# RWKV scan: where in a slot ScalarE and VectorE empty the fill banks

## The diff under test

In VectorE's and in ScalarE's loop over the slots, the two lines that empty the fill banks of the slot before move up from the end of the slot. They now stand directly behind the stage copies, ahead of the closing, the preparation and the sample step. No instruction is added or left out, and TensorE's program is as it was.

```diff
@@ VectorE
             for tile in (old, new):
                 if tile:
                     vector_rwkv_stage(led, m, V_, *tile)
+            fill(late)
+            late = PLAN.get(s, ())
             if post:
                 vector_rwkv_post(led, m, V_, *post)
             if prep:
                 vector_rwkv_prep(led, m, V_, *prep)
             if step is not None:
                 vector_few(led, m, V_, step)
-            fill(late)
-            late = PLAN.get(s, ())
```

## What the kernel has to compute

```python
z = h @ W['w_in_ab']                       # projection; its columns give r, k, v
zs = za + W['rwkv_mu'] * (za_prev - za)    # mix with the token before
decay = jnp.exp(-DECAY_SCALE * jax.nn.sigmoid(W['rwkv_w0'] + jnp.tanh(dw) @ W['rwkv_w_up']))
a = jax.nn.sigmoid(W['rwkv_a0'] + da @ W['rwkv_a_up'])
def step(S, inp):
    sa = jnp.einsum('bhvk,bhk->bhv', S, kk_t)
    S = (S * w_t[:, :, None, :]
         - sa[..., None] * (kk_t * a_t)[:, :, None, :]
         + v_t[..., None] * k_t[:, :, None, :])
    return S, jnp.einsum('bhvk,bhk->bhv', S, r_t)
mod = cond @ W['w_ada'][layer] + W['b_ada'][layer]   # also computed in strips during the scan
```

## Baseline

| what | value |
|---|---|
| median of three runs | 2360.28 us |
| the profiled execution's own time | 2340.18 us |
| its span, slowest core | 2338.2 us |
| TensorE matmul busy | 2142.9 us, 92% |
| VectorE busy | 1182.1 us, 51% |
| ScalarE busy | 704.7 us, 30% |
| TensorE busy in 300 to 350 us | 47.66 of 50 us |
| TensorE busy in 600 to 650 us | 40.16 of 50 us |
| ScalarE copies of modulation strips in 250 to 740 us | 32, 0.37 us each, the first at 263.7, the last turned at 728.5 us |
| matmuls of the chain that ended last | 69% of the span in one group of all matmuls |

### One profiled run, no edit

The page is one execution under the profiler, slowest core; times in us unless marked ns, Lnnn a source line. Parts: engine busy times, 40 slices in busy tenths (PEclk is TensorE's granted clock), DMA queues, the critical chain, the costliest instruction groups (busy, mean ns, idle before and its releaser), DMA issues.

```text
span 2338.2 us, 45854 instructions; the slowest of 8 cores (2323.7 to 2338.2 us)
## 1 busy us (share of the span) xinstructions
PE 2142.9 (92%) x19695; PEld 1861.7 (80%) x19695; DVE 1182.1 (51%) x2249; ACT 704.7 (30%) x1297; POOL 73.5 (3%) x133
## 2 busy tenths in 40 slices
PE   6899899898888987799999999999999999999887
PEld 4556666666566876598999999999999898778887
DVE  4236655566644977435644554455445853442412
ACT  5434443454434223313211111111121422342100
POOL 1000000000000200000000000000000000111000
PEclk8899999999878989899999999999999999999998
DMA  9210301204222220030111111111111023325685
GB/s 297 77 37 21 108 13 53 86 20 129 95 94 81 65 91 20 19 118 28 54 55 37 37 55 55 37 37 55 55 37 45 28 73 103 97 91 172 200 241 155
DMA packets 150381, 185.11 MB, mean 79 GB/s; under 512 B 4494, under 2 KB 139061, under 8 KB 149924
## 3 DMA queue, kind: packets, MB, share of 16 engines
q1 hardware_dynamic: 142712, 162.06, 22.0%
q0 software_dynamic: 6576, 19.48, 2.8%
q10 hardware_dynamic: 892, 0.65, 0.1%
HBM read 176.02 MB, written 6.14 MB: 78 GB/s over the span
## 4 chain that ended last, share of the span: by engine, by line
PE 72%; DVE 13%; issue 8%; ACT 5%; ACTq 1%; DMA 0%; POOL 0%; DVEq 0%; POOLq 0%
PE banks L976 69%; DVE x_buffer L1937 3%; PE banks L980 3%; DVE work L1931 2%; DVE mix_buffer L1931 2%; DVE w_lo L1931 2%; ACT work L2873 1%; DVE work L1937 1%; ACT L2873 1%; ACT x_buffer L2873 1%; DVE h_buffer L1937 1%; DVE h_buffer L1931 1%; ACTq L2886 1%; ACT mix_buffer L2876 0%; DVE work L1940 0%
## 5 line engine op out<-in xcount | busy, mean ns | idle before, releaser
L1937 DVE SCALAR_TENSOR_TENSOR x_buffer<-banks,modT,x_buffer 128x684 f32<-128x684 f32 (+2 forms) x408 | 234.4, 575 | 136.2 <-PE banks L976 124.7
L1931 DVE TENSOR_TENSOR work<-work 128x64 f32<-128x64 f32 (+7 forms) x210 | 113.1, 539 | 311.4 <-ACT work L2873 305.7
L976 PE MATMUL banks<-h_hi,w_hi 128*128 128x342 f32 (+1 forms) x1152 | 246.5, 322 | 8.5 <-DVE h_lo L1937 5.6
L976 PE MATMUL banks<-h_hi,w_lo 128*128 128x342 f32 (+1 forms) x1152 | 245.7, 321 | 0.0
L976 PE MATMUL banks<-h_lo,w_hi 128*128 128x342 f32 (+1 forms) x1152 | 245.7, 321 | 0.0
L976 PE MATMUL banks<-h_buffer,weight_ring 128*128 128x342 f32 (+1 forms) x672 | 229.3, 475 | 13.8 <-ACT h_buffer L2873 9.8
L976 PEld LDWEIGHTS banks<-h_hi,w_hi 128*128 128x128 f32 x1152 | 194.2, 189 | 12.3 <-issue 8.5
L2873 ACT ACTIVATE work<-banks 128x256 f32<-128x256 f32 (+5 forms) x134 | 65.8, 491 | 442.0 <-PE banks L976 438.8
L976 PEld LDWEIGHTS banks<-h_hi,w_lo 128*128 128x128 f32 x1152 | 194.9, 189 | 0.0
L976 PEld LDWEIGHTS banks<-h_lo,w_hi 128*128 128x128 f32 x1152 | 194.6, 189 | 0.0
L976 PEld LDWEIGHTS banks<-h_buffer,weight_ring 128*128 128x128 f32 x672 | 121.8, 194 | 77.3 <-issue 27.4
(11 more groups left out here) (315 smaller groups left out, 3134.8 us busy)
## 6 DMA issues: line engine op xcount, KB each, us to landing
weight_ring<-in_w_ada SPq DMA_DIRECT2D x48, 1024.0 KB, 5.5
weight_ring<-in_w_up SPq DMA_DIRECT2D x32, 1024.0 KB, 5.4
weight_ring<-in_w_down SPq DMA_DIRECT2D x32, 1024.0 KB, 5.1
weight_ring<-in_diff_w_qkv SPq DMA_DIRECT2D x12, 1024.0 KB, 5.7
weight_ring<-in_w_out SPq DMA_DIRECT2D x8, 1024.0 KB, 6.7
weight_ring<-in_w_in_ab SPq DMA_DIRECT2D x12, 512.0 KB, 5.9
x_spill<-x_buffer SPq DMA_DIRECT2D x1, 4112.0 KB, 24.7
x_buffer<-x_spill SPq DMA_DIRECT2D x1, 4112.0 KB, 13.8
```

What stands on the lines that cost most here:

```text
L976: return nc.tensor.matmul(out, lhsT, rhs, start=start, stop=stop)
L1931: do(v.tensor_tensor(out, x, y, op), *steps)
L1937: do(v.scalar_tensor_tensor(out=out, in0=x, scalar=s, in1=y, op0=o1, op1=o2), *steps)
```

## A guess before measuring

The prediction took TensorE to bound the scan, with only its waits for VectorE and ScalarE movable. Gains of 5 (scalings), 4 (strips) and 2 us (first pair), less 5 us of cost, gave 6 us off: 2354 us, between 2343 and 2364 us.

## Timing with the edit

The kernel needs nearly the same time, 0.35% less.

The kernel with the change took 2348.92 us in the median of 11 runs, beside 2356.38 us for the kernel before in 11 runs on the same chip. The ratio is 0.9965, with a 95% interval of 0.9955 to 0.9976: 0.35%, or 8.2 us of 2356.38, less.

A forecast was written before the change was run, and what follows sets the result against it.

The forecast's parts named there:

- the 0.3% that it set as the border between faster and the same: Whole kernel: faster by over 0.3% had chance 0.42, within 0.3% 0.41, slower 0.17.
- That only TensorE's waits behind VectorE and ScalarE can move: In the scan, 250 to 740 us: TensorE waited 14.2 us for stage products, 10.6 for VectorE's copies, 11.3 for strip copies.
- A gain of 5 us from scalings no longer behind ScalarE's preparation and closing: In 7 of 28 slots: 12 of VectorE's 17.8 us of waits for scalings go; TensorE sees 5 us.
- A gain of 4 us from the strips, and 2 us more from a batch ahead of 250 us: Strip copies ahead of exponentials save perhaps 4 of 11.3 us; the first pair, ahead of 250 us, adds about 2.
- The step that in the last pair most waits stay: Last pair: few fill slots have other ScalarE work, so most waits for strip copies there stay.
- A cost of 5 us from VectorE's uncovered waits: Some 25 slots where only VectorE has preparation: 0.6 us more idle at 358.1 us, 15 us in all, TensorE sees perhaps 5.
- the very slot that the prediction named: At 358.09 us: the preparation product, moved behind the mixing, leaves VectorE idle until 358.96 us, 0.6 us more.
- The sum of 6 us less: Whole kernel: 5 + 4 + 2 - 5 = 6 us off, 2354 us.
- The strongest way to the other side: Uncovered wait paid in full at each slot, squares late too: 15 us paid, 8 won, 2367 us; no separate chance given.

## Review

### Why the prediction was right in its time and direction, and where its steps missed

The main cause of the measured outcome is ScalarE's new order. With the emptying of the fill banks (its fill) moved up on ScalarE alone, the kernel took 7.1 us less, its cores compared at one granted clock of 0.95. About half of that (3.7 us, measured with the strips alone moved up) comes from the strips of the modulation, whose copies and biases ScalarE now does ahead of its table loads and exponentials. The other part (2.9 us, measured alone) comes from its scalings of the projection banks and its decay sigmoids, two of which no longer stand between exponentials and logarithms and cost no table load of their own. VectorE's new order is a cost: alone it made the kernel 6.0 us slower, and beside ScalarE's it gave back 2.6 us. The change as a whole took 4.5 us off at one clock; the comparison of whole runs, on another chip and with the clock in it, gave 8.2 us.

The prediction said 2354 us, 6 us less than before, between 2343 and 2364 us, and the measured median was 2348.92 us against 2356.38 us (ratio 0.9965). That is just beyond the 0.3% that it set as the border between faster and the same, and the interval, 0.24 to 0.45%, holds that border. Its steps:

- **That only TensorE's waits behind VectorE and ScalarE can move.** This held at one clock. Waits and span went the same way: -2.3 us of waits and -3.7 us of span with the strips alone, -2.0 and -2.9 us with ScalarE's scalings and decay alone, -6.6 and -7.1 us with all of ScalarE's fill, +3.7 and +6.0 us with VectorE's alone (the last two profiled at lower clocks than the kernel before, which changes waits too). But the clock moves as well, and the prediction put that at nothing.
- **A gain of 5 us from scalings no longer behind ScalarE's preparation and closing.** The mechanism was right, the size too high: with ScalarE's scalings and decay moved alone the kernel took 2.9 us less. The prediction assumed that 12 of VectorE's 17.8 us of waiting for scalings would go, and 4.9 us went. Most of that is two waits of 2.27 us, where the scaling had stood behind a decay sigmoid, logarithms and their table loads; that the sigmoid would need no load of its own was not in the prediction. Five waits of 1.73 us stayed: there ScalarE's stage copies stand ahead of the scaling (in the kernel before at 258.92, 259.50 and 260.11 us, the scaling at 260.30 us), and the change leaves them there.
- **A gain of 4 us from the strips, and 2 us more from a batch ahead of 250 us.** The total of 6 us stood against 3.7 us measured, and it was reached wrongly. The first pair's batch was not ahead of 250 us: the first strip copy was at 263.7 us, inside the window whose 11.3 us of waits for strip copies had been counted. The step that in the last pair most waits stay failed too. Of the 11.3 us 9.8 went, since nearly all stood in four slots with table loads on ScalarE, one of them in the last pair, and 2.1 us of waiting for biases went beside it, also in the last pair. But what was not in the sum came back: 1.3 us in each of the first three pairs for a stage copy, now behind the same table load, and 2.68 us in the last pair for a VectorE product behind such a copy. So 9.8 + 2.1 - 3.9 - 2.7 = 5.3 us of waits were won in the kernel with the change. With the strips alone 2.3 us more came back as waits for products into `x_buffer`.
- **A cost of 5 us from VectorE's uncovered waits.** The mechanism was right and seen in the very slot that the prediction named (0.27 us became 1.00 us, and TensorE's wait 0.32 us became 1.04 us). What failed is the count. The prediction had some 25 such slots with 0.6 us each, 15 us of VectorE, of which TensorE would see 5. From 250 to 745 us the wait grew in four, by 0.73 us each, and TensorE saw all of it: 2.9 us in the trace, 2.6 us by the spans.
- **The sum of 6 us less.** With the sizes measured it is 3.7 + 2.9 - 2.6 = 4.0 us, against 4.5 us measured at one clock. The sum left out TensorE's clock. On the chip where the change was measured once more it was 0.0022 higher with the change, which is 3.6 of the 8.1 us by which the mean span of its cores fell. That the sum came near is luck: three terms were too large, two of them gains and one a cost, and a term that it lacked came on top.
- **The strongest way to the other side** wanted 15 us paid by VectorE's uncovered waits. VectorE moved alone, the worst case for that, cost 6.0 us.

What stays open is how much of the higher clock is the change's doing. The mean clocks of whole runs don't settle it. Over the runs that the ratios use, the kernel with VectorE's fill alone moved up had a mean clock 0.0025 above that of the kernel before, and the one with projection banks and decay moved up on both engines 0.0047 above it, both with an interval above zero, though neither moved a strip copy.

Single places say more. They are the long waits for a strip copy in the first three pairs, on 8 cores of the profiled executions, 24 in the kernel before, of 1.7 to 2.5 us. In the 12 us from 1 us ahead of each, the mean clock was below 1.00 at all 24. Where such waits were left in place it fell as well, at 21 of 23 with VectorE's fill moved alone. Behind the waits of about 1.3 us that took their place it fell at 12 of 19 with the change, at 4 of 18 with the change on the other chip, at 3 of 22 with the strips moved alone and at 9 of 20 with ScalarE's whole fill moved alone. The mean clock of these 12 us was 0.79 before, and 0.91 and 0.97 behind the shorter waits of the change on the two chips. For three places of 12 us in a span of 2338 us that is 0.002 to 0.003 more mean clock, an estimate from these figures, and of the size of the 0.0022 measured. So the shorter waits give back clock as well. That this is all of the 3.6 us was not shown, as no run changed the clock alone.

### What to carry to other kernels

When work on an in-order engine is moved ahead of other work, ask first what now stands behind it and who waits for that: here the exponentials that had delayed a strip copy delayed the next stage copy instead. Of the 11.9 us of waits for strips that went with the change, 6.6 us came back as other waits. Where one engine finishes what another began, move the producer's part early and leave the consumer's part late, so that the consumer's own work covers the wait; at one clock ScalarE's part moved up alone gave 7.1 us, both parts together 4.5 us. Look too at which function stands next to which: moving a sigmoid out from between exponentials and logarithms took two table loads of 1.28 us off ScalarE. And find the single slots that hold a wait's total before judging which of them a change can reach: four slots, each with a table load, held almost all of the 11.3 us of waits for strip copies, and four others 2.9 us of cost from VectorE's move.

### What the runs showed of the hardware

**Table loads.** A table load of ScalarE took 1.28 us each time, and the next activation began 1.30 us after the load's start (279.54 to 280.84 us). The Trainium skill, page "ScalarE: Activation LUTs", section "What ACT_TABLE_LOAD costs", states 1283 ns for the load, which agrees, and about 1380 ns of drain for every switch, which this trace doesn't show: the copy before the load ended at 279.52 us, and the whole switch took 1.3 us. The measurement decides here. A logarithm followed by an exponential had a load for each of them (683.88 and 685.47 us in the kernel with the change).

**TensorE's clock after a short wait.** In the kernel before the granted clock fell behind each long wait for a strip copy and took some microseconds to come back. The windows of the kernel before, around its 2.42 us wait (window, length, busy of TensorE, its weight loads, VectorE, ScalarE and GpSimd, granted clock, DMA share, GB/s):

```profile
274.00:276.00 2.00, 0.00 (x0) 0.00 (x0) 1.90 (x4) 1.87 (x5) 0.00 (x0) 1.00 1.13 342
276.00:278.00 2.00, 1.78 (x17) 1.14 (x20) 1.72 (x3) 0.43 (x2) 0.00 (x0) 0.71 0.25 69
278.00:280.00 2.00, 2.00 (x32) 1.36 (x24) 0.29 (x1) 0.00 (x0) 0.00 (x0) 0.50 0.09 20
280.00:282.00 2.00, 2.00 (x18) 1.18 (x16) 1.04 (x2) 1.32 (x4) 0.00 (x0) 0.94 0.86 245
```

and of the kernel after, around its 1.29 us wait:

```profile
282.00:284.00 2.00, 1.34 (x25) 1.25 (x25) 1.61 (x3) 0.49 (x2) 0.00 (x0) 0.73 0.66 156
284.00:286.00 2.00, 2.00 (x7) 1.20 (x6) 1.86 (x4) 1.07 (x3) 0.00 (x0) 0.50 0.86 206
286.00:288.00 2.00, 2.00 (x35) 1.39 (x34) 0.00 (x0) 1.06 (x4) 0.00 (x0) 0.92 0.11 33
```

In both the clock went from 1.00 to 0.50 (from 2.4 to 1.2 GHz); the kernel after had 1.00 in the window ahead, from 280 to 282 us. On this core the shorter wait did not spare the kernel the fall at this place. With the strips alone moved up it did, behind a wait of 1.27 us at 277.19 us:

```profile
276.00:278.00 2.00, 0.81 (x24) 0.81 (x24) 1.25 (x3) 0.98 (x3) 0.00 (x0) 1.00 1.08 319
278.00:280.00 2.00, 1.58 (x10) 0.72 (x6) 1.86 (x5) 1.39 (x5) 0.00 (x0) 1.00 0.94 263
```

Over the profiled executions of the change on two chips, of the strips alone and of ScalarE's fill alone, the clock fell behind 28 of 79 waits of about 1.3 us, and in the kernel before behind 24 of 24 of 1.7 to 2.5 us. Four 64x64 products took 0.28 us at full clock (at 272.72 us in the kernel before) and 0.48 us at 283.12 us after. The Trainium skill, page "TensorE: Matmul & The Clock Gate", section "Part 1: The HAM clock gate", says that the gate knows two rates, 1.2 and 2.4 GHz; the 0.50 and 1.00 of these windows agree, and values between are windows in which it switched. A wait of TensorE can thus cost more than its own length, by the products that run at the lower clock behind it.
